# A two-layer encoder trunk on eight cores: norms worked block by block inside output projections and FFNs, the final norm taken per token on turned tiles, first weights asked for a stage ahead

### What does this kernel compute?

```python
def rmsnorm(x, g):
    y = xf * lax.rsqrt(jnp.mean(xf * xf, axis=-1, keepdims=True) + NORM_EPS)
    return (y * g).astype(x.dtype)

def swiglu(h, w_gate, w_up, w_down):
    return (jax.nn.silu(h @ w_gate) * (h @ w_up)) @ w_down

for layer in range(2):
    hn = rmsnorm(h, norm_mix_g[layer])
    proj = hn @ in_w                       # columns feed two mixers
    ...                                    # layer 0: S5 and SSD, layer 1: retention and GLA
    h = h + concat(y_a, y_b) @ out_w
    h = h + swiglu(rmsnorm(h, norm_ffn_g[layer]), ffn_gate_w[layer], ffn_up_w[layer], ffn_down_w[layer])
return rmsnorm(h, final_norm_g)
```

### Which lines change?

1. `norm_T` remains only before layer 0. The norm ahead of each FFN is done inside the output projection: ACT squares half blocks, PE does a block's 8 ones matmuls after tile 3 of the next block, DVE does two scalings behind each of the tiles 4 to 7. The fourth block's squares are taken at the start of the FFN, its ones matmuls behind the second up group, its root ahead of the third Silu, its scalings behind products 6 to 9.
2. Layer 1's norm is done in FFN 0's second half: the first two blocks tile by tile between the gate and up groups (a square on ACT, one ones matmul on PE, later the root and the scalings), the last two behind the down groups. Their scalings come first on DVE in `project_vg`.
3. `final` is gone. In FFN 1 each finished tile of `hT` is turned on PE (4 float32 transposes) behind the next down group; ACT squares the turned tile with a running sum per token, DVE multiplies it by the gain into token-major `ot`; when a half is complete, a sum per token, Ln and Exp on 128x8, one scaling per 128 tokens, and the store.
4. The first three `wg`, `wu` of an FFN are asked for at the start of the output projection, the first three `wv` at the end of FFN 0, the first two `wqk` jobs in `project_vg`.
5. `hnT` becomes one tile that stays; some tiles of the mixers now lie in it (`Bs`, `BT`, `CT`, `DI`, `stg`), with the same shapes.

The core of the diff:

```diff
+def norm_block(C, gi, b, k, rs):
+    blk = slice(b * 512, (b + 1) * 512)
+    return C.nc.vector.scalar_tensor_tensor(C.hnT[:, k, blk], C.hT[:, k, blk], C.gcols[:, gi, k:k + 1], rs,
+                                            ALU.mult, ALU.mult)
...
 def ffn(C, layer, F):
...
+        if not last:
+            for ji in range(3):
+                nc.gpsimd.dma_start(out=C.wv[ji][:], in_=wslice(I["od_in_w"][0], VG_JOBS[ji][0], 512)).then_inc(*C.wv_in[ji].inc())
...
+        def ones(i):
+            b, k = sq_of(i)
+            t_.wait_ge(*squared.at(i))
...
+            t_.matmul(ssp[b % 2][:], C.onesb[:], sqr[i % 8][:], start=(k == 0), stop=(k == KT - 1)).then_inc(*summed.inc())
+        def turn(m):
+            dt_, blk, tok = down_of(m)
+            t_.wait_ge(*added.at(m))
...
+            for j in range(4):
+                ins = t_.transpose(ssp[m % 2][:, j * 128:(j + 1) * 128],
+                                   hT[:, dt_, tok.start + j * 128:tok.start + (j + 1) * 128], C.identf[:])
...
+                    if n == 1:
+                        t_.wait_ge(*sq_in.at(1))
+                        for k in range(KT):
+                            ins = t_.matmul(ssp[0][:], C.onesb[:], sq_last(k), start=(k == 0), stop=(k == KT - 1))
+                        ins.then_inc(*sum_in.inc())
+                    if not last and 3 <= r < 19:
+                        ones(r - 3)
...
+                    if last and n % ND > 0:
+                        turn(n - 1)
+                    if not last and n > ND:
+                        ones(n - 1)
...
     def act():
+        def t_square(m):
+            s.wait_ge(*turned.at(m))
...
+            for j in range(4):
+                ins = s.activation(junk[:, m % 2, j, :], ssp[m % 2][:, j * 128:(j + 1) * 128], AF.Square,
+                                   accum_out=ss[:, blk * 4 + j, dt_:dt_ + 1])
...
+                if not last and 1 <= r < 17:
+                    square(r - 1)
+                if not last and r in (13, 21):
+                    root((r - 13) // 8)
...
+        if last:
+            t_rooted(1)
+            for t in (1, 3, 5, 7):
+                s.activation(ot[:, t, :], ot[:, t, :], AF.Copy, scale=rt[:, 1, t:t + 1]).then_inc(*fin_s.inc())
+        else:
+            root(2)
+            root(3)
...
     def dve():
+        def keep(m):
+            v.wait_ge(*t_sq.at(m))
...
+            v.tensor_tensor(ot[:, blk * 4:blk * 4 + 4, dt_ * 128:(dt_ + 1) * 128],
+                            ssp[m % 2][:, :].rearrange("p (j c) -> p j c", j=4),
+                            gb[:, dt_ * 128:(dt_ + 1) * 128].unsqueeze(1).to_broadcast([128, 4, 128]),
+                            ALU.mult).then_inc(*t_kept.inc())
...
+def out_proj_run(C, F, wo, order, operand, pe_waits, sp, o_mm):
...
+    def pool():
+        for n in range(3):
+            F.ask(C, n)
...
+                if b > 0 and dt_ == 3:
+                    t_.wait_ge(*squared.at(2 * b - 1))
...
+                    for k in range(KT):
+                        ins = t_.matmul(ssp[(b - 1) % 2][:], C.onesb[:], sq[(b - 1) % 2][:, k, :], start=(k == 0),
+                                        stop=(k == KT - 1))
...
 def project_vg(C, hnT):
...
     def pool():
-        for ji in range(len(jobs)):
-            if ji >= 3:
-                nc.gpsimd.wait_ge(*v_mm.at((ji - 2) * NT - 1))
+        for ji in range(3, len(jobs)):
+            nc.gpsimd.wait_ge(*v_mm.at((ji - 2) * NT - 1))
...
+        nc.gpsimd.wait_ge(*v_mm.at(6 * NT - 1))
+        ask_ret_qk(C, 0)
+        ask_ret_qk(C, 1)
...
     def dve():
+        for b in (2, 3):
+            for k in range(KT):
+                norm_block(C, 1, b, k, C.rs[b % 2][:]).then_inc(*hn_made.inc())
```

More of the change, by code:

```diff
@@ L351, in pe @@
+                        ins = t_.matmul(dps[n % 2][:], wd[w % 2][:, f, :], aT[:, f, blk * 512:(blk + 1) * 512],
+                                        start=(f == 0), stop=(f == FT - 1))
                     ins.then_inc(*downed.inc())
-    def act():
[L354 to L358, removed]
@@ L371, in dve @@
[L371 to L377, removed]
+                        v.wait_ge(*downed.at(half * ND - 1))
+                    if n == (FT - 4) * BH:
+                        v.wait_ge(*sum_in.at(0))
@@ new lines, in dve @@
+                    if last and r == 0:
+                        keep(ND - 1)
+                        t_summed(0)
+                    if last and 4 <= r < 12:
+                        if r == 4:
+                            v.wait_ge(*t_root.at(0))
+                        v.tensor_scalar(ot[:, r - 4, :], ot[:, r - 4, :], rt[:, 0, r - 4:r - 3], None,
+                                        ALU.mult).then_inc(*fin_v.inc())
+            for m in range(half * ND, (half + 1) * ND):
+                dt_, blk, tok = down_of(m)
+                v.wait_ge(*downed.at(m))
+                v.tensor_tensor(hT[:, dt_, tok], dps[m % 2][:], hT[:, dt_, tok], ALU.add).then_inc(*added.inc())
+                if last and m % ND > 0:
+                    keep(m - 1)
@@ new lines, in dve, with sp @@
+        if last:
+            keep(2 * ND - 1)
+            t_summed(1)
+            v.wait_ge(*t_root.at(1))
+            for t in (0, 2, 4, 6):
+                v.tensor_scalar(ot[:, t, :], ot[:, t, :], rt[:, 1, t:t + 1], None, ALU.mult).then_inc(*fin_v.inc())
+    def sp():
+        nc.sync.dma_start(out=gb[:], in_=I["final_norm_g"].partition_broadcast(128)).then_inc(*gb_in.inc())
+        for half in range(2):
+            for t in range(8):
+                if half == 0:
+                    nc.sync.wait_ge(*fin_v.at(t))
+                else:
+                    nc.sync.wait_ge(*(fin_v.at(8 + t // 2) if t % 2 == 0 else fin_s.at(t // 2)))
+                r0 = half * 1024 + t * 128
+                nc.sync.dma_start(out=C.out[r0:r0 + 128, :], in_=ot[:, t, :]).then_inc(*stored[t].inc())
+        for e in stored:
+            nc.sync.wait_ge(*e.now())
@@ L470, in serial @@
+    if last:
+        sp()
+    C.release(m0)
 def serial(e, ev, ins):
@@ L508, in layer0_mixer @@
     C.release(mS)
-    mo = C.mark()
     wo = out_proj_load(C, I["ev_out_w"][0], 12)
     ssd_stage(C)
-    ssd_out_proj(C, wo)
-    C.release(mo)
-    C.release_right()
+    F = FfnWeights(C, 0)
+    out_proj_0(C, F, wo)
+    C.release_right(1)
+    C.rs = [C.sbuf_r("rs", [128, 512], F32) for _ in range(2)]
+    C.wv = [C.sbuf_r("wv", [128, KT, 512], BF16) for _ in range(3)]
+    ffn(C, 0, F)
     C.release(m0)
@@ L1705, in pe @@
                 n = ji * NT + t
+                if ji == 0 and t in (8, 12):
+                    nc.tensor.wait_ge(*hn_made.at(7 if t == 8 else 15))
                 if n >= 4:
```

485 lines of the change are left out of this document (269 added, 216 removed).

### What did one profiled run look like?

How to read it: one execution, slowest core, us unless ns; L and a number is a source line. 1 busy time by engine, 2 the same in 40 slices (tenths; PEclk the granted TensorE clock), 3 DMA queues, 4 the chain that set the end, 5 groups by cost and what they waited for, 6 DMA issues and landing times. The chain is left out here.

```text
span 2833.3 us, 33288 instructions; the slowest of 8 cores (2809.0 to 2833.3 us)
## 1 busy us (share of the span) xinstructions
PE 2124.5 (75%) x11183; PEld 1044.5 (37%) x11183; DVE 1059.5 (37%) x1786; ACT 823.0 (29%) x1399; POOL 482.5 (17%) x450
## 2 busy tenths in 40 slices
PE   3349468466686999999399966935539789999984
PEld 3124135344332444444144422413324234444433
DVE  6318647677423211211411433546731322111113
ACT  4418359233202110110343301626640211001103
POOL 0000035323001211221000043023320022122100
PEclk8569679677797999999699977966759889999987
DMA  5252240300104877886254355475642077788742
GB/s 143 17 104 69 82 46 2 68 20 20 38 0 45 79 72 76 79 81 62 50 125 105 92 65 87 88 180 161 174 147 69 0 75 74 68 82 77 72 46 119
DMA packets 469764, 216.61 MB, mean 76 GB/s; under 512 B 377392, under 2 KB 451152, under 8 KB 469472
## 3 DMA queue, kind: packets, MB, share of 16 engines
q0 software_dynamic: 320864, 96.03, 32.9%
q1 hardware_dynamic: 148736, 118.46, 14.7%
HBM read 253.58 MB, written 56.87 MB: 110 GB/s over the span
## 5 line engine op out<-in xcount | busy, mean ns | idle before, releaser
L327 PE MATMUL gps<-hnT,wg 128*128 128x512 bf16 x1408 | 336.0, 382 | 26.4 <-DMA wg<-ffn_gate_w 26.4
L335 PE MATMUL ups<-hnT,wu 128*128 128x512 bf16 x1408 | 333.8, 380 | 0.0
L349 PE MATMUL dps<-aT,wd 128*128 128x512 bf16 x1408 | 308.0, 380 | 7.9 <-DMA wd<-ffn_down_w 6.6
L369 DVE TENSOR_TENSOR aT<-ups,sg 128x512 bf16<-128x512 f32 x176 | 121.7, 691 | 505.4 <-PE ups L335 505.4
L358 ACT ACTIVATE sg<-gps 128x512 f32<-128x512 f32 x176 | 105.2, 598 | 653.8 <-PE gps L327 653.8
L1709 PE MATMUL pv<-wv,hnT 128*128 128x512 bf16 x1024 | 223.8, 382 | 27.1 <-DMA wv<-od_in_w 27.1
L327 PEld LDWEIGHTS gps<-hnT,wg 128*128 128x128 bf16 x1408 | 138.3, 98 | 195.5 <-issue 31.3
L307 POOL DMA_DIRECT2D wg<-ffn_gate_w x88 | 77.5, 880 | 769.5 <-PE ups L335 434.3
L349 PEld LDWEIGHTS dps<-aT,wd 128*128 128x128 bf16 x1408 | 137.3, 98 | 177.9 <-issue 15.7
L335 PEld LDWEIGHTS ups<-hnT,wu 128*128 128x128 bf16 x1408 | 138.2, 98 | 167.7 <-issue 2.7
L1709 PEld LDWEIGHTS pv<-wv,hnT 128*128 128x128 bf16 x1024 | 100.7, 98 | 150.6 <-issue 31.5
(11 more groups left out here) (341 smaller groups left out, 3252.8 us busy)
## 6 DMA issues: line engine op xcount, KB each, us to landing
wg<-ffn_gate_w POOLq DMA_DIRECT2D x88, 256.0 KB, 4.4
wu<-ffn_up_w POOLq DMA_DIRECT2D x88, 256.0 KB, 5.5
wd<-ffn_down_w POOLq DMA_DIRECT2D x32, 704.0 KB, 8.9
xt<-x SPq DMA_DIRECT2D x16, 512.0 KB, 5.5
wv<-od_in_w POOLq DMA_DIRECT2D x8, 1024.0 KB, 11.4
d_V<-vs SPq DMA_DIRECT2D x64, 128.0 KB, 1.9
d_G<-vs SPq DMA_DIRECT2D x64, 128.0 KB, 1.7
Vc<-d_V SPq DMA_DIRECT2D x16, 512.0 KB, 5.3
```

Source lines behind the costliest of these rows:

```text
L327: ins = nc.tensor.matmul(gps[n % 2][:], wg[w % 3][:, k, :], hnT[:, k, t0:t0 + 512], start=(k == 0), stop=(k == KT - 1))
L335: ins = nc.tensor.matmul(ups[n % 2][:], wu[w % 3][:, k, :], hnT[:, k, t0:t0 + 512], start=(k == 0), stop=(k == KT - 1))
L349: ins = nc.tensor.matmul(dps[n % 2][:], wd[w % 2][:, f, :], aT[:, f, blk * 512:(blk + 1) * 512], start=(f == 0), stop=(f == FT - 1))
L369: nc.vector.tensor_tensor(aT[:, ft, blk * 512:(blk + 1) * 512], ups[n % 2][:], sg[n % 2][:], ALU.mult).then_inc(*acted.inc())
```

### How long did it take before?

| | |
|---|---|
| time of the runs shown, us | 2910.99, 2838.24, 2835.32; median 2838.24 |
| time of the profiled execution, us | 2834.84 |
| its span on the slowest core (core 5), us | 2833.3 |
| spans of the eight cores, us | 2809.0 to 2833.3 |
| TensorE matmul busy | 2124.5 us, 75% of the span |
| VectorE busy | 1059.5 us, 37% |
| ScalarE busy | 823.0 us, 29% |
| GpSimd busy | 482.5 us, 17% |
| gate, up and down matmuls of the two FFNs, busy | 336.0 + 333.8 + 308.0 us |

### What was predicted before the run?

The kernel was taken as TensorE's work plus serial stages between. Savings A 33.5, D 31.2, B 48.8, C 17.0 and E 57.5 sum to 188.0 us, from span 2833.3 to 2645.3, time 2647 us; range 2624 to 2680.

### Did it help?

Faster: a run takes 6.8% less time than it did.

Six runs of the changed kernel have a median of 2649.8 us (2635.18 to 2900.18), six of the kernel before 2834.66; the ratio is 0.9322, 95% interval 0.9298 to 0.9346. Ratios are taken over undisturbed runs, and each of these medians also holds disturbed ones, in which the cores of one die show a lower granted clock (0.785 to 0.794 in the changed kernel's run of 2900.18 us); the changed kernel's four undisturbed runs have a median of 2640.3 us. The profiled execution took 2655.99 us, its slowest core (core 2) 2654.5.

The account below looks back on a forecast made before the run.

Parts of the forecast that it names:

- A: Ahead of FFN 0: norm inside the projection and weights asked early save 33.5 us of a 49.0 us stretch.
- B: Layer 1's norm inside FFN 0, wv asked early: saves 48.8 of 62.7 us before the first pv.
- C: wqk asked for early in project_vg: first wait shortened, second wait and a restart gone, saving 17.0 us.
- E: The end: final norm moved into FFN 1, saving 57.5 us; turns cost 14.5, tail 20.4, last stretch before 90.0.
- D: Ahead of FFN 1: norm inside the projection and weights asked early save 31.2 of 46.7 us.
- I take 6: Delay of the yA and mb loads by early weights in flight: 6 us each, from 0 to about 12.5.
- Rival 1: Transfers collide: yA and mb each 12.5 us late, FFN 0's barrier held 10; 22 us more, 2669; chance 0.2.
- rival 3: More saved: no collision, both FFNs start without a restart; 12 + 4.5 us less, 2630; chance 0.1.
- I take 1: POOL's drain at FFN 0's end holds the barrier by 1 us, at most 10 past its own time.
- rival 5: Norms' waits move into the FFN loops, PE waiting at roots and ones matmuls; 2660 us, no chance of its own.
- Rival 2: Turned tiles in FFN 1 cost double, 28 us instead of 14.5, longer tail; 17 more, 2664; chance 0.15.
- Rival 4: Dense stretches lose their clock, slower than before; 2947 us at a granted 0.80; chance 0.03.

Follow-up runs that it names:

- changed again: The changed kernel run and profiled once more with no edit; 2636.31 us median, ratio 0.9332.
- e9: Changed kernel with the norm ahead of FFN 1 a stage of its own again, weights still asked for early; 2670.26 us, ratio 0.9418.
- e4: Changed kernel with POOL asking for the first three wg and wu only when the projection's first tile is done; ratio 0.9306.
- e5: Changed kernel with only the first wv asked for at the end of FFN 0, the second and third at project_vg's start; 2631.88 us, 0.9291.
- e6: Changed kernel with no wv asked for in FFN 0, all at the start of project_vg; 2652.35 us, ratio 0.9359.
- e2: Changed kernel with the first two sets of wqk asked for in project_ret_qk again; 2657.88 us, ratio 0.9367.
- e10: Changed kernel with four places for wqk, the third and fourth set also asked for in project_vg; 2615.74 us, ratio 0.9236.
- e3: Changed kernel with each turned tile turned twice into the same place, 256 float32 transposes instead of 128; 2659.51 us, ratio 0.9372.
- e8: Changed kernel with FFN 1 without turns and the earlier kernel's final stage behind it; 2696.64 us, ratio 0.9516.

### Why was the prediction right, and where its steps were off?

The mechanism was right: the serial stages went, TensorE took on the work that was named, and the first weights were there in time. The predicted 2647 lies 2.8 us from the median, 9 from the profiled execution and 6.7 from the 2640.3 of the result. The closest of these is luck, as the stretches show:

| stretch | predicted | before to changed again |
|---|---|---|
| projection 0 (A without 8 ones) | -35.2 | -38.7 |
| FFN 0 (B, and those 8) | -47.1 | -45.4 |
| middle (C, and 6 for mb) | -11.0 | -15.3 |
| projection 1 (46.7 - 2.6 - 5.2) | -38.9 | -38.8 |
| FFN 1 and tail (E, and 8 ones) | -55.8 | -59.9 |
| sum, with vg | -188.0 | -198.3 |

**A and D.** The serial chain went, and 2.3 us stay between the last add and the first `gps`. The ones matmuls cost about what was said: e9 puts the norm's share of D at 32.8, where 32 was expected with them and 39 without. The step that missed is "I take 6" for `yA` and `mb`: the waits grew by 1.0 and 3.5 us in the mean. Against that, A started from 49.0, a window of the slowest core; from the last add to the first `gps` it was 46.9 in the mean of the cores. The nearest row, `ngt` beside three `wv`, was a poor stand-in: six pieces of 256 KB are half the bytes. The transfers that paid were the weights': on core 2 a landing of `wg` took 21.4 us at most, and a projection takes some 100 us or more. The Trainium skill's rule of queues served packet by packet in turn (DMA: Bandwidth & Descriptors, section Queues, rings and completion order) was weighed as if the second queue stayed full throughout the load. With 1.5 MB in it, `yA` landed after 9.0 us instead of 8.0, and the first `mb` after 10.9 instead of 8.0 (means of the cores, changed kernel again); behind them, in e4, after 8.6 and 8.5. Rival 1 fell, and rival 3 had the better half: 4.5 us of collision, not 12, and no restart ahead of FFN 0. "The restart in slow clock is there before and after" missed there: the first sixteen matmuls of FFN 0 took 5.70 us on core 5 before and 3.45 on core 2 after, and the first eight took 1.89 on all eight cores of both profiles. Ahead of FFN 1 two cores of the first profile, and one of the second, had no restart.

**B.** "I take 1" for POOL's drain was too little: e5 shows 3.0. The mechanism was named, the size lay inside its bounds (0 to 10). The 62.7 us that B started from are the slowest core's too, 59.4 in the mean; the restart that went ahead of FFN 0 made good 2.2 of it. With the norm and the weights split by e6, 12.2 us of B are the weights' and the rest is the norm's. The roots cost PE nothing: in FFN 0 of core 2 it waits 1.5 us for the last square and 1.4 for adds, so rival 5 didn't come. The 16 scalings in `project_vg` hid too (222.9 us against 223.1).

**C.** 19.1 by e2, 17.0 predicted. The 2 us between them are within what untouched stretches differ by. That the third and fourth set stay held, and e10 shows what they were worth.

**E.** Its text gives back 2.5 us for the down weights and its sum 2.4, which changes nothing. Turns 14.5 predicted, 13.3 measured (e3); tail 20.4 predicted, 19.2 measured to the end from the last `dps`; the term as a whole 57.5 predicted, 58.5 by undoing it (e8). Rival 2, turns at the low clock's price, fell.

**Rival 4** is where the luck lies. The savings were 10 us larger than the sum, and in the first profile core 2 gave 21.4 us back (493.6 against 472.2), because its clock fell to 0.81 for the last 120 us. The die that kept its clock had a slowest span of 2638.2. It came in one of twelve profiles, on the four cores of one die and for 92 us or more on each, on two of them far ahead of the changed parts: the 0.03 stood for the whole kernel at that level and not for a piece of it. That the dense stretches bring it, which was the rival's reason, isn't shown: they are the same in the eleven profiles without it.

The Trainium skill names this level (TensorE: Matmul & The Clock Gate, Part 1): 13/16 for the whole die, once three cores of it run dense matmuls. The level agrees with the rows' 0.81, and that it was one die's four cores agrees too. The condition isn't what these traces show: in all profiles eight cores ran FFNs of 460 us and more, and nearly always at 0.99 or 1.00.

### What carries over to other kernels?

A wait's row counts from when the engine fell idle, so a load that is asked for behind a norm and a barrier is charged with their time: price an earlier ask by the time from the asking to the engine's start, or by the wait behind the barrier. A norm that can be computed block by block beside matmuls saves its whole chain and costs only TensorE's ones matmuls (here an estimated 6.9 us, against 39.7 for the chain: 32.8 of e9 and 6.9). Where an early ask frees one wait, look at whether the same queue still holds the next ones: two more free places (22.5 us) were worth no less than the first two asks (19.1).

### What was not expected of the hardware?

- A barrier can be held by transfers nobody needs yet: POOL's drain took 26.3 us behind three `wv`, 14.1 behind one, 8.7 where only the last `wd` was in flight (core 0 of each), and ended 0.2 to 0.4 us after the last of them had landed.
- A granted clock of 0.81 on the four cores of one die in one of twelve profiles, on two of them in other stretches of the kernel than on the other two, while the other die kept 1.00.
- A restart at the low clock (of TensorE's two levels, 1.2 and 2.4 GHz) is not sure after a short pause. After the same 2.42 us of idling the first eight `gps` of FFN 0 took 1.89 us on all eight cores of the first two profiles; those of FFN 1 took 3.46 on core 2 and 1.89 on core 5. Core 2 at the start of FFN 0, then core 5 at the start of FFN 1:

```profile
855.51 1.89 PE L406 MATMUL gps<-hnT,wg 128*128 128x512 bf16 x8 [2.42 <-SPq L174]
```

```profile
2145.97 1.89 PE L406 MATMUL gps<-hnT,wg 128*128 128x512 bf16 x8 [2.42 <-DVEq L174]
```
